# A fourth tile of the key selection searched bit by bit in a two-layer trunk on one core

## The diff under test

The tile of 640 keys (tile 4) joins the tiles that are searched bit by bit. The plan of ScalarE's passes grows from 96 to 128, VectorE gets a fourth update after every two rounds ahead of the loop, and the rounds of tile 4 in the attention loop are replaced by the seven pieces of `finish_bits`, in the 16 steps before the tile needs them. The small columns of the search move from a shared tile to one of their own.

```diff
--- before.py
+++ after.py
@@ -756,8 +756,9 @@
 
         kidup = score[:, 2 * T * HD:4 * T * HD]
 
-        small = st[:, :, :].rearrange("p a b -> p (a b)")
-        b_sign, b_count, b_past, b_sum, b_try, b_hit, b_over, b_at, b_need = (small[:, 3 * q:3 * q + 3] for q in range(9))
+        BITS = (7, 6, 5, 4)
+        small = sb("small", [P, 9 * len(BITS)])
+        b_sign, b_count, b_past, b_sum, b_try, b_hit, b_over, b_at, b_need = (small[:, len(BITS) * q:len(BITS) * (q + 1)] for q in range(9))
 
         def sc(i):
             return score[:, offs[i] - offs[2]:offs[i + 1] - offs[2]]
@@ -772,7 +773,7 @@
         ki_done = sem("ki_done"); ki_copied = sem("ki_copied"); qi_done = sem("qi_done"); qi_copied = sem("qi_copied"); qi_roped = sem("qi_roped")
         qi_high = sem("qi_high"); qi_low = sem("qi_low"); qi_turned = sem("qi_turned"); qi_ready = sem("qi_ready")
         ki_var = sem("ki_var"); ki_dev = sem("ki_dev"); ki_ready = sem("ki_ready"); ki_turned = sem("ki_turned")
-        counted = [sem(f"counted{j}") for j in range(3)]; tried = [sem(f"tried{j}") for j in range(3)]; edged = sem("edged")
+        counted = [sem(f"counted{j}") for j in range(len(BITS))]; tried = [sem(f"tried{j}") for j in range(len(BITS))]; edged = sem("edged")
         ki_high = sem("ki_high"); ki_low = sem("ki_low"); dots_done = sem("dots_done"); relu_done = sem("relu_done"); dots_used = sem("dots_used")
         kv_done = sem("kv_done"); kv_copied = sem("kv_copied"); k_roped = sem("k_roped"); k_turned = sem("k_turned"); k_high = sem("k_high"); k_low = sem("k_low")
         proj_done = sem("proj_done"); q_copied = sem("q_copied"); q_roped = sem("q_roped"); pstep = sem("pstep")
@@ -830,13 +831,12 @@
 
 
         RPT = TOPK // 8
-        BITS = (7, 6, 5)
         NBIT = 32
         PIECES = 7
         rounds = [(i, r) for i in range(2, T) for r in range(PIECES if i in BITS else RPT)]
         EARLY = 2 * RPT
         passes = [(j, k) for k in range(NBIT) for j in range(len(BITS))]
-        KV_PASSES, Q_PASSES = (4, 4, 4, 4, 4, 4), (11, 11, 10, 10, 10, 10, 10, 0)
+        KV_PASSES, Q_PASSES = (5, 5, 5, 5, 5, 5), (14, 14, 14, 14, 14, 14, 14, 0)
         assert sum(KV_PASSES) + sum(Q_PASSES) == len(passes)
 
 
@@ -853,7 +853,7 @@
             plan = [[] for _ in range(NS)]
             for i in range(2, T):
                 todo = [(at, r) for at, r in rounds[EARLY:] if at == i]
-                first = 0 if i == 4 else H * (i - 1) - 4
+                first = H * (i - 1) - 4
                 steps = range(first, H * i - 4)
                 room = sum(max(step_of_pe(s) - step_of_dve(s), 10) for s in steps)
                 n, given = 0, 0
@@ -1499,6 +1499,7 @@
                 search(*rounds[2 * k], between=(0, k))
                 search(*rounds[2 * k + 1], between=(1, k))
                 update(2, k)
+                update(3, k)
 
 
             def masked(s):
```

## What the kernel has to compute

```python
dots = einsum('bthd,bsd->bths', qi_t, ki)                 # 8 index heads of 64
score = einsum('bths,bth->bts', relu(dots), wi_t)
score = where(admissible, score, -inf)                    # key_chunk <= q_chunk, chunks of 64
_, idx = lax.top_k(score, 256)                            # 256 keys for each token
# attention of 16 heads over the chosen keys only, softmax, times v, then the output projection
```

## Where the time went without the edit

| | before |
|---|---|
| median of 3 runs | 2560.6 us (2558.37 to 2561.74) |
| profiled execution, its own time | 2558.63 us |
| profiled execution, span | 2556.6 us |
| busy in the span: TensorE, VectorE, ScalarE, GpSimd | 2283.2, 1899.5, 1616.4, 389.0 us |
| mean granted TensorE clock | 0.939 of full speed |

### One profiled run, no edit

One profiled execution on the slowest core, in us unless ns is written; L12 is line 12 of the kernel. 1 busy time (PEld: TensorE's weight loads), 2 busy tenths in 40 slices (PEclk: granted clock), 3 DMA queues, 4 the chain that ended last, 5 costly groups with the idle time before them and its releaser, 6 DMA issues. The chain is left out here.

```text
span 2556.6 us, 30515 instructions
## 1 busy us (share of the span) xinstructions
PE 2283.2 (89%) x10330; PEld 1689.8 (66%) x10330; DVE 1899.5 (74%) x2488; ACT 1616.4 (63%) x2137; POOL 389.0 (15%) x328
## 2 busy tenths in 40 slices
PE   7999597699999999579999889999949999999991
PEld 4444186488888888455545666788727888888881
DVE  5999853799999988555778465444248999999885
ACT  2454551588888887414888444556417888888872
POOL 0888600100000000200322000000000000000002
PEclk9999798799999999789999699999969999999995
DMA  9200000999999999660002100000049999999995
GB/s 311 86 0 1 11 33 35 363 401 398 400 399 400 400 401 400 231 219 1 1 5 98 33 26 25 26 26 26 9 153 377 399 399 400 399 401 399 402 346 214
DMA packets 230373, 553.08 MB, mean 216 GB/s; under 512 B 15417, under 2 KB 31873, under 8 KB 230048
## 3 DMA queue, kind: packets, MB, share of 16 engines
q1 hardware_dynamic: 213632, 500.30, 52.2%
q0 software_dynamic: 13824, 50.34, 5.1%
q10 hardware_dynamic: 2832, 1.34, 0.2%
HBM read 497.42 MB, written 58.20 MB: 217 GB/s over the span
## 5 line engine op out<-in xcount | busy, mean ns | idle before, releaser
L2056 DVE TENSOR_TENSOR m_ring_low<-ring,m_hw 128x1024 fp32r<-128x1024 f32 x768 | 910.9, 1223 | 80.5 <-ACT m_hw L1790 75.2
L1790 ACT ACTIVATE m_hw<-ring 128x1024 fp32r<-128x1024 f32 x768 | 796.6, 1059 | 198.0 <-PE ps L93 142.9
L91 PE MATMUL ps<-m_hw,m_xhl 128*128 128x512 f32 x1024 | 411.7, 402 | 8.4 <-DVE m_xhl L2072 8.4
L93 PE MATMUL ps<-m_hw,m_xhl 128*128 128x512 f32 x1024 | 406.1, 397 | 0.0
L92 PE MATMUL ps<-m_ring_low,m_xhl 128*128 128x512 f32 x1024 | 405.2, 396 | 0.0
L1749 POOL DMA_INDIRECT m_xg<-hr_dram,m_toku x64 | 69.7, 1090 | 1187.1 <-PE ps L1893 990.6
L463 PE MATMUL ps<-c_hnT,ring 128*128 128x512 f32 x512 | 224.0, 598 | 5.6 <-DMA ring<-in_conv_w_in_dram 4.3
L91 PEld LDWEIGHTS ps<-m_hw,m_xhl 128*128 128x128 f32 x1024 | 193.9, 189 | 52.5 <-DVE m_xhl L2072 9.6
L1109 ACT ACTIVATE ring<-ps 128x1024 f32<-128x1024 f32 (+7 forms) x144 | 99.2, 689 | 201.2 <-PE ps L1276 200.5
L93 PEld LDWEIGHTS ps<-m_hw,m_xhl 128*128 128x128 f32 x1024 | 193.9, 189 | 45.9
L92 PEld LDWEIGHTS ps<-m_ring_low,m_xhl 128*128 128x128 f32 x1024 | 194.1, 190 | 43.6
(11 more groups left out here) (294 smaller groups left out, 3422.6 us busy)
## 6 DMA issues: line engine op xcount, KB each, us to landing
ring<-in_moe_w_gate_dram SPq DMA_DIRECT2D x64, 2048.0 KB, 16.7
ring<-in_moe_w_up_dram SPq DMA_DIRECT2D x64, 2048.0 KB, 17.1
ring<-in_moe_w_down_dram SPq DMA_DIRECT2D x64, 2048.0 KB, 15.9
y_dram<-m_y SPq DMA_DIRECT2D x64, 512.0 KB, 14.4
ring<-in_conv_w_in_dram SPq DMA_DIRECT2D x16, 512.0 KB, 7.5
hr_dram<-ring SPq DMA_DIRECT2D x16, 512.0 KB, 2.7
ring<-in_attn_w_in_dram SPq DMA_DIRECT2D x4, 2048.0 KB, 25.3
y_dram<-in_x_dram SPq DMA_DIRECT2D x15, 512.0 KB, 19.8
```

Source lines behind the costliest of these rows:

```text
L91: pe.matmul(out, a_high, b_high, start=start, stop=False)
L93: return pe.matmul(out, a_low, b_high, start=False, stop=stop)
L1790: act.activation(hw[:, at % AHEAD, :], src, ACT.Copy).then_inc(high, 1)
L2056: dve.tensor_tensor(lowp(u, q), raw(u, q), hw[:, at % AHEAD, :].bitcast(F32), ALU.subtract).then_inc(low, 1)
```

## Measured

Run time stayed within half a per cent, up by 0.5%.

| | before | after |
|---|---|---|
| median | 2561.74 us (2558.37 to 2565.22, 5 runs) | 2574.06 us (2571.93 to 2577.43, 5 runs) |
| profiled execution, its own time; span | 2558.63 us; 2556.6 us | 2572.67 us; 2570.9 us |
| mean granted TensorE clock | 0.939 | 0.937 |

The ratio is 1.005 with a 95% interval of 1.0038 to 1.0063: the kernel became slower by 12.3 us. Timed again beside another kernel it took 2575.59 us against 2558.24 us, a ratio of 1.0068 (1.0051 to 1.0085). The time lies in the stated range.

What follows compares the result with a forecast made beforehand. The prediction took ScalarE's passes, mixed in program order with the copies the projections need, to set the pace there instead of TensorE. Its terms, 17 - 6 = +11 us, gave 2571.5 us, range 2562 to 2582 us.

Steps and rivals of the forecast that it cites:

- The passes cost about 17 us of stretch: In key-value and query projections, 29.3 us of added ScalarE passes leave 2 to 3 us idle; stretch grows 17 us.
- TensorE then waits for ScalarE instead of setting the pace: In the projections, where TensorE is busy 131.8 of 133 us, the added passes make it wait for ScalarE.
- The updates of VectorE fit in its idle 28.9 us: In the projections, 32 added updates of two small operations, at most 15 us, fit in VectorE's idle time.
- The attention loop gives back about 6 us: First 60 loop steps: of ScalarE's 12.9 us wait for masked scores, only the part caused by removed rounds returns.
- The sum: Whole kernel: 17 us in the projections less 6 us in the loop, +11 us; slower by over 0.2%: 76%.
- The strongest way to the other side: Passes fill ScalarE's idle projection time, attention loop gives back more: 14 - 20 = -6 us, about 2554.5 us; faster: 10%.

## Afterwards

### Why the forecast of about 11 us slower held, and where its parts missed

The main cause of the slowdown is ScalarE's time in the projections. Thirty-two sign passes over 640 keys, 0.92 us each, came to an engine that was busy 135.6 of 154.5 us there (the key-value and query projections ahead of the attention loop), and all of them stand ahead of the last copies that the attention loop waits for. The stretch grew by 18.4 us, to 172.9 us. With nothing but these passes added to the kernel before, the loop began 18.8 us later and the kernel took 20.7 us more; with the set of passes doubled in the changed kernel it took 22.8 us more again, and the loop began 24.4 us later.

**The passes cost about 17 us of stretch.** Right in its kind and 2 us short: the window grew by 19 us. The pass was put at 0.92 us and took 920 ns. ScalarE was said to keep 2 to 3 us idle of 14.9; in the matching window it kept 7.4 us (144.6 busy of 152), 6.3 of them in one wait for the first query product of TensorE. The other way, its busy time grew by 26.5 us instead of the 29.3 us of the passes. The two errors cancelled in part.

**TensorE then waits for ScalarE instead of setting the pace.** Right: waits of TensorE for the rotated queries, which hang on ScalarE's copies, went from 4.8 to 21.1 us, with one pause of 14.9 us.

**The updates of VectorE fit in its idle 28.9 us.** Wrong as a statement on VectorE, though it did no harm to the sum. They were put at 15 us at most and at nothing in the sum; they made VectorE's work 10.2 us longer. With the updates alone added to the kernel before, the kernel took 12.5 us more and the loop began 6.5 us later. VectorE's idle time lay early, where ScalarE makes few passes; later its turns (two rounds and three updates, 3.99 us) followed each other without a gap, and each became 0.32 us longer. In the changed kernel this is hidden: VectorE waits 26.9 us for the passes, and the passes alone start the loop as late as both together. Two nearly critical chains run side by side here, so the costs of the parts (18.8 and 6.5 us in the loop's start) do not add; the whole has 18.9 us.

**The attention loop gives back about 6 us.** Mis-sized: 3.7 us in the two profiles, and about 2.5 us of that is due to the rounds. Eight profiled kernels, four with these rounds or a load like them on VectorE and four without, pair up by TensorE's granted clock in the first four tiles of the loop: at 0.85, 0.84, 0.83 and 0.82 those without were 1.8, 2.8, 2.6 and 2.6 us faster. The 12.9 us that ScalarE waited for masked scores became 10.1 us, so only 2.8 us of that wait went with the rounds and the rest stayed. The argument behind the term, that most of the 52 us of rounds ran while TensorE worked, held.

**The sum.** +11 us was said; 12.3 us (9.7 to 16.1 by the interval) and 17.4 us (13.0 to 21.7) were measured in two comparisons. In the two profiles the parts are +18.4 us in the projections and -3.7 us in the loop, with +1.1 us ahead of them and -1.5 us behind. Both parts missed to the same side, so that 11 us came as near as it did to 12.3 us is partly luck. The strongest way to the other side needed ScalarE's idle time filled completely and 20 us back from the loop; 10.6 us stayed idle and the loop gave about 3.

### What to carry to other kernels

Before work is moved from one engine to another, look at the stretch where it lands: ScalarE's 18.95 us of idle time took up only 8.4 us of 26.8. Of the 10.6 us that stayed, 6.3 us were a wait for TensorE's first query product and 3.2 us one for its last transposition, and such a wait is filled only by work that stands ahead of it in the engine's program. With the set of passes doubled, which put more of them ahead of the first wait, that wait fell to 1.1 us. So count not only the idle time but what it waits for, and how much of the new work can stand ahead of it. When several engines are nearly full in one stretch, test each added part by itself; their costs need not add: here the larger one (18.8 us in the loop's start) hid the other (6.5 us). And work taken from an engine that is busy 58% of a stretch (106.4 of 184 us) gives back only what waits for it, here about 3 us of 52. To see so small a difference, compare traces at the same granted clock.

### What was not expected of the hardware

Two operations on 128x1 columns, 214 and 158 ns by their own records, lengthened a turn of VectorE by 0.32 us and not by their sum of 0.37: the second starts 0.24 us after the first and the next operation 0.08 us after the second. A row of passes with an accumulated sum runs at the length of the ACTIVATE alone (in the changed kernel a 640-key pass starts at 1396.70 us, the next one at 1397.61 us); the 0.2 us read of the sum overlaps both neighbours.
